# The last two feature blocks of the down product taken by token half, with the first half's norm, scaling and stores ahead of the second half's

## What was changed

In the second pass the last four products are taken in another order: (n, t) = (14, 0), (15, 0), (14, 1), (15, 1), where before it was (14, 0), (14, 1), (15, 0), (15, 1). So the first half of the tokens is complete after i = 29. The statistics of products 28 and 29 are issued inside product 30, after its matmul f = 14, and that of product 30 inside product 31, at the same place. ScalarE computes the first half's scale ahead of the square of product 30. VectorE scales the first half in two groups: ten blocks between the additions of products 29 and 30, and six blocks after the addition of product 30. The second half's 16 scalings come last. The stores of the second pass are 32 of 256 KB (one half of a block each, 2 KB runs in each partition), where they were 16 of 512 KB. `final` now handles one half; the first pass calls it twice and otherwise keeps its work and order.

```diff
--- before.py
+++ after.py
@@ -1172,6 +1172,10 @@
 
     GUB = (4, 0, 2, 6)
 
+    def spot(p, i):
+
+        return (14 + i % 2, (i - 28) // 2) if p and i >= 28 else (i // 2, i % 2)
+
     def on_gpsimd(e):
         def feed_to(a, b):
             for i in range(a, b):
@@ -1251,10 +1255,11 @@
                     if n == 8:
                         e.wait_ge(u_mm, 176)
                     e.dma_start(out=X3[n], in_=k.X2[1, n]).then_inc(x3_ld[n], 16)
-                for n in range(16):
-                    e.wait_ge(y_sc, 16 + n + 1)
-                    e.dma_start(out=k.y[1, n], in_=X3[n]).then_inc(s_y, 16)
-        e.wait_ge(s_y, 256)
+                for t in range(2):
+                    for n in range(16):
+                        e.wait_ge(y_sc, 16 + 16 * t + n + 1)
+                        e.dma_start(out=k.y[1, n, :, tsl(t)], in_=X3[n][:, tsl(t)]).then_inc(s_y, 16)
+        e.wait_ge(s_y, 512)
 
     def on_tensor(e, last_values, last_stat):
         def memory():
@@ -1285,7 +1290,7 @@
                     m.then_inc(m_mm, 1)
 
         def down_stat(p, j):
-            n, t = j // 2, j % 2
+            n, t = spot(p, j)
             e.wait_ge(d_sq, 32 * p + j + 1)
             e.matmul(out=bank(6 + t), lhsT=ones, rhs=sq[j % 4], start=n == 0, stop=n == 15).then_inc(d_st, 1)
 
@@ -1438,7 +1443,7 @@
                 if i == 0:
                     xo_stat(p, 31)
             for i in range(32):
-                n, t = i // 2, i % 2
+                n, t = spot(p, i)
                 if i >= 4:
                     e.wait_ge(d_x3, 32 * p + i - 3)
                 else:
@@ -1449,11 +1454,15 @@
                     if n == 0 and f >= 42:
                         e.wait_ge(a_act, 88 * p + 2 * f + t + 1)
                     m = e.matmul(out=bank(i % 4), lhsT=place(("d", p, n, f // 16))[:, f % 16, :], rhs=act(f)[:, tsl(t)], start=f == 0, stop=f == NFC - 1)
+                    if p and i == 30 and f == 14:
+                        down_stat(1, 28)
+                        down_stat(1, 29)
+                    if p and i == 31 and f == 14:
+                        down_stat(1, 30)
                 m.then_inc(d_mm, 1)
-                if i >= 2:
+                if 2 <= i < (30 if p else 32):
                     down_stat(p, i - 2)
-        for j in (30, 31):
-            down_stat(1, j)
+        down_stat(1, 31)
 
     def on_scalar(e, last_norm):
         def inv(src, dst, scale, power):
@@ -1498,7 +1507,7 @@
             e.activation(out=sq[i % 4], in_=X1[:, n, tsl(t)], func=AF.Square).then_inc(w_sq, 1)
 
         def scale_down(p, t):
-            e.wait_ge(d_st, 32 * p + 31 + t)
+            e.wait_ge(d_st, 62 + 2 * t if p else 31 + t)
             inv(bank(6 + t), rs[:, tsl(t)], 1.0 / D, 0.5).then_inc(f_rs, 1)
             e.wait_ge(f_rs, 2 * p + t + 1)
 
@@ -1570,13 +1579,14 @@
                 e.activation(out=sq[i % 2], in_=bank(GUB[i % 4]), func=AF.Silu).then_inc(g_si, 1)
             e.wait_ge(a_act, 88 * p + 88)
             for i in range(32):
-                n, t = i // 2, i % 2
+                n, t = spot(p, i)
+                if p and i == 30:
+                    scale_down(1, 0)
                 e.wait_ge(d_x3, 32 * p + i + 1)
                 if i >= 4:
                     e.wait_ge(d_st, 32 * p + i - 3)
                 x3 = XB[n % 4] if p == 0 else X3[n]
                 e.activation(out=sq[i % 4], in_=x3[:, tsl(t)], func=AF.Square).then_inc(d_sq, 1)
-        scale_down(1, 0)
         scale_down(1, 1)
 
     def on_vector(e, last_take, last_finish):
@@ -1586,10 +1596,15 @@
                 e.wait_ge(m_mm, h + 1)
                 e.tensor_tensor(out=xkT[:, h, :], in0=bank(4 + h % 2)[:, 0:MEM], in1=rsm, op=ALU.mult).then_inc(m_ev, 1)
 
-        def final(p, n, src, scale):
-            for t in range(2):
-                m = e.scalar_tensor_tensor(out=src[:, tsl(t)], in0=src[:, tsl(t)], scalar=cols[:, C_GFIN + n:C_GFIN + n + 1], in1=scale[:, tsl(t)], op0=ALU.mult, op1=ALU.mult)
-            m.then_inc(y_sc, 1)
+        def final(n, t, src, scale):
+            return e.scalar_tensor_tensor(out=src[:, tsl(t)], in0=src[:, tsl(t)], scalar=cols[:, C_GFIN + n:C_GFIN + n + 1], in1=scale[:, tsl(t)], op0=ALU.mult, op1=ALU.mult)
+
+        def final_half(t, a, b):
+
+            e.wait_ge(f_rs, 3 + t)
+            e.wait_ge(d_sq, 62 + 2 * t)
+            for n in range(a, b):
+                final(n, t, X3[n], rs).then_inc(y_sc, 1)
 
         def query(p, t, h):
             q = 8 * p + 4 * t + h
@@ -1647,9 +1662,10 @@
                     n = (i - 6) // 5
                     e.wait_ge(rs3_ld, 16)
                     e.wait_ge(yc_ld[n % 4], 16 * (n // 4 + 1))
-                    final(0, n, YC[n % 4], rs3)
+                    final(n, 0, YC[n % 4], rs3)
+                    final(n, 1, YC[n % 4], rs3).then_inc(y_sc, 1)
             for i in range(32):
-                n, t = i // 2, i % 2
+                n, t = spot(p, i)
                 e.wait_ge(d_mm, 32 * p + i + 1)
                 if p == 0:
                     e.wait_ge(xb_ld[n % 4], 16 * (n // 4 + 1))
@@ -1658,10 +1674,11 @@
                     e.wait_ge(x3_ld[n], 16)
                     x3 = X3[n]
                 e.tensor_tensor(out=x3[:, tsl(t)], in0=bank(i % 4), in1=x3[:, tsl(t)], op=ALU.add).then_inc(d_x3, 1)
-        e.wait_ge(f_rs, 4)
-        e.wait_ge(d_sq, 64)
-        for n in range(16):
-            final(1, n, X3[n], rs)
+                if p and i == 29:
+                    final_half(0, 0, 10)
+                if p and i == 30:
+                    final_half(0, 10, 16)
+        final_half(1, 0, 16)
 
     return on_gpsimd, on_sync, on_tensor, on_scalar, on_vector
```

## The computation

```python
D_MODEL, BATCH, SEQ, NORM_EPS = 2048, 8, 2048, 1e-6
FFN_HIDDEN = 5632

def rms_norm(x, g, eps=NORM_EPS):
    xf = x.astype(jnp.float32)
    y = xf * lax.rsqrt(jnp.mean(xf * xf, axis=-1, keepdims=True) + eps)
    return (y * g.astype(jnp.float32)).astype(x.dtype)

def reference(x, mem, positions, ...):
    ...
        hf = rms_norm(x, g_ffn[layer])
        x = x + (jax.nn.silu(hf @ w_gate[layer]) * (hf @ w_up[layer])) @ w_down[layer]

    return rms_norm(x, g_final)
```

## Baseline

| what | value |
|---|---|
| time before, median of 3 runs | 3748.24 us (3745.97 to 3749.47) |
| profiled execution: its own time | 3766.62 us |
| profiled execution: span of the slowest core (core 2) | 3764.8 us |
| spans of the 8 cores in it | 3727.8 to 3764.8 us |
| granted TensorE clock, by core | 0.965 to 0.975 |
| PE busy over the span | 3482.2 us (92%) |
| DVE busy over the span | 1285.9 us (34%) |
| ACT busy over the span | 1042.5 us (28%) |
| matmuls of the down product (L1451, both passes) | 614.2 us, 379 ns each |

### Its profile

How to read it: one execution, slowest core, us unless ns; L and a number is a source line. 1 busy time by engine, 2 the same in 40 slices (tenths; PEclk the granted TensorE clock), 3 DMA queues, 4 the chain that set the end, 5 groups by cost and what they waited for, 6 DMA issues and landing times.

```text
span 3764.8 us, 44104 instructions; the slowest of 8 cores (3727.8 to 3764.8 us)
## 1 busy us (share of the span) xinstructions
PE 3482.2 (92%) x15693; PEld 1510.9 (40%) x16008; DVE 1285.9 (34%) x1712; ACT 1042.5 (28%) x1543; POOL 451.5 (12%) x643
## 2 busy tenths in 40 slices
PE   6999996887888898989999999999989999999996
PEld 2344442322332233534444444444434444444443
DVE  3575422454544463133233331001133333331002
ACT  4401114665755674351000000001351000000000
POOL 1133311111101101120000000000020000000000
PEclk9999998998987899999999999999999999999998
DMA  8345456446344336755444446665556555555443
GB/s 145 57 106 110 94 140 134 76 72 107 66 87 66 63 62 160 161 125 109 75 79 79 79 73 146 133 125 122 137 130 137 101 104 108 107 94 152 77 77 109
DMA packets 291065, 393.90 MB, mean 105 GB/s; under 512 B 176675, under 2 KB 204323, under 8 KB 290084
## 3 DMA queue, kind: packets, MB, share of 16 engines
q0 software_dynamic: 73520, 233.40, 34.7%
q1 hardware_dynamic: 217334, 157.67, 16.4%
HBM read 474.35 MB, written 78.14 MB: 147 GB/s over the span
## 4 chain that ended last, share of the span: by engine, by line
PE 74%; DMA 5%; DVE 2%; ACT 1%; issue 1%; POOL 0%; another core or an unknown queue 0%; DVEq 0%; ACTq 0%; SPq 0%; POOLq 0%
PE psA L1451 16%; PE psB L1436 8%; PE psA L1436 8%; PE psA L1429 8%; PE psB L1429 8%; PE psA L1384 6%; DMA arena<-arena 5%; PE psB L879 3%; PE psB L864 3%; PE psA L845 3%; PE psB L867 3%; PE psA L831 2%; PE psA L848 2%; PE psA L1362 1%; PE psA L1315 1%
## 5 line engine op out<-in xcount | busy, mean ns | idle before, releaser
L1451 PE MATMUL psA<-arena 128*128 128x512 bf16 x2761 | 614.2, 379 | 3.0
L1075 POOL DMA_DIRECT2D arena<-wst x328 | 173.9, 536 | 1981.1 <-PE psA L1451 517.0
L1451 PEld LDWEIGHTS psA<-arena 128*128 128x128 bf16 x2816 | 275.5, 98 | 332.3
L1436 PE MATMUL psB<-arena 128*128 128x512 bf16 x1381 | 316.3, 379 | 1.5
L1436 PE MATMUL psA<-arena 128*128 128x512 bf16 x1380 | 316.3, 379 | 1.5
L1429 PE MATMUL psA<-arena 128*128 128x512 bf16 x1380 | 316.1, 379 | 1.4
L1429 PE MATMUL psB<-arena 128*128 128x512 bf16 x1378 | 316.0, 379 | 1.5
L933 ACT ACTIVATE arena<-psA 128x1024 bf16<-128x1024 f32 x256 | 261.7, 1022 | 166.5 <-PE psA L848 164.7
L924 ACT ACTIVATE arena<-psA 128x1024 bf16<-128x1024 f32 x256 | 261.9, 1023 | 133.1 <-PE psA L831 109.9
L1660 DVE TENSOR_TENSOR arena<-psA,arena 128x512 f32<-128x512 f32 x64 | 44.2, 691 | 574.5 <-PE psA L1451 565.7
L879 PE MATMUL psB<-arena 128*128 128x512 bf16 x506 | 144.1, 396 | 99.1 <-DMA arena<-arena 98.7
(11 more groups left out here) (165 smaller groups left out, 3657.3 us busy)
## 6 DMA issues: line engine op xcount, KB each, us to landing
arena<-wst POOLq DMA_DIRECT2D x296, 512.0 KB, 6.1
arena<-s_x SPq DMA_DIRECT2D x48, 512.0 KB, 6.7
arena<-pst POOLq DMA_DIRECT2D x36, 512.0 KB, 7.4
arena<-xt SPq DMA_DIRECT2D x32, 512.0 KB, 6.0
s_x<-arena SPq DMA_DIRECT2D x64, 256.0 KB, 2.3
y<-arena SPq DMA_DIRECT2D x32, 512.0 KB, 3.9
arena<-wst POOLq DMA_DIRECT2D x32, 384.0 KB, 5.4
arena<-xp POOLq DMA_DIRECT2D x16, 512.0 KB, 51.3
```

The lines of the kernel that those rows point to most:

```text
L1075: e.dma_start(out=ring_place(k, i)[:, 0:n, :], in_=k.wst[k.stream.block(name), :, 0:n, :]).then_inc(k.w_ld[i % RING], 16)
L1436: m = e.matmul(out=bank(b + 1), lhsT=place(("u", p, f))[:, c, :], rhs=H[:, c, tsl(t)], start=c == 0, stop=c == 15)
L1451: m = e.matmul(out=bank(i % 4), lhsT=place(("d", p, n, f // 16))[:, f % 16, :], rhs=act(f)[:, tsl(t)], start=f == 0, stop=f == NFC - 1)
```

## Measured

Run time stayed within half a per cent, down by 0.3%.

The changed kernel took 3736.86 us (median of 8 runs, lowest 3733.55) against 3747.99 us for the kernel before (median of 8, lowest 3745.97): 11.1 us less. The ratio is 0.997, with a 95% interval of 0.9958 to 0.9982, so it is faster, and by less than half a per cent. Some executions of either kernel are disturbed and far longer; the ratio leaves them out, and without them the medians are 3736.5 and 3747.4 us, 10.9 us apart.

The account below looks back on a forecast made before the run. TensorE bounds the kernel until its last down product, then a serial tail with stores at the transfer limit. The end moves from 3764.8 to near 3752.8, 12.0 us saved: 3736.2 us predicted, between 3732.0 and 3741.0.

Parts of the forecast that it names:

- The room beside the products: Until the last down product: VectorE waits 9.02 us of each 9.66 us product, so scalings and stores fit beside the last two.
- When the first scale is ready: In the product starting at 3713.7: statistics 3.3 us in, done about 3717.6; table load and pair give the scale about 3720.5.
- TensorE's stand: Inside the last product: ten scalings delay product 30's addition and square, so TensorE waits about 1.6 us.
- The second scale: After the last product, ending at 3735.1: one pair without a table load gives the scale at 3738.8, 0.3 us earlier.
- The scalings: VectorE's tail after the last product: 10.6 us of scaling left, where 32 scalings took 21.3 us.
- The end of the stores: After the second scale: 4.2 MB at about 375 GB/s take 11.2 us, plus 2.8 around them; end near 3752.8.
- The way in which it could have failed: Last stores: 2 KB runs at half the rate, 4.2 MB in 22 us, time about 3747 us; same 0.06, slower 0.02.

Follow-up runs that it names:

- the regrouped scalings: The changed kernel with its first-half scalings split 5 and 11 about the addition of product 30, in place of 10 and 6; ratio to the kernel before 0.9973.

## Afterwards

### Why the prediction was right

The main cause: half of the last scalings and half of the last stores, 16 scalings of 0.665 us and 4.2 MB, now run while TensorE does the last two down products. Both had to move. The tail is taken from VectorE's addition for product 29, the third last, to the end of the span, as a median over the eight cores. In the kernel before it took 50.64 us. With the first half's scalings put back behind the last product, and its early scale kept, it took 47.16 us; with the scalings early but their stores held back 52.30; with both early 38.90. The timed kernel went from 3747.99 to 3736.86 us.

Point by point:

- **The room beside the products.** The prediction rested on VectorE's 9.02 us of idle time in a product of 9.66. The room was there: the first group of ten scalings ran from 3700.48 to 3707.2 and the group of six from 3707.71 to 3711.8, all ahead of the addition at 3715.53, and the matmuls beside them had a granted clock of 1.00 (the 2.4 GHz level). The ten did overrun the addition of product 30, and that has its price below.
- **When the first scale is ready.** Forecast 6.8 us after the start of product 30, from statistics at 3.3, a load of 1.28, Ln 0.69 and Exp 0.63. Measured 6.8 (3693.69 to 3700.48). The Trainium skill, "ScalarE: Activation LUTs", section "What ACT_TABLE_LOAD costs", gives 1283 ns for the load and a further 1380 ns of drain, 2.66 us in all. The trace agrees on the load (1.28) and shows no drain behind it: Ln began at 3698.90, 0.02 us after the load ended. The load began 0.08 us after the end of the statistic that it waited for, so none is seen ahead of it either. The load is on the path: scale, ten scalings, addition of product 30, square and TensorE's stand follow one upon the other. A drain of 1.38 us would have made the stand longer by about as much (an estimate from the page's figure and that order), and the forecast, which left it out, would have been too low.
- **TensorE's stand.** Forecast 1.6 us inside the last product, because ten scalings delay the addition of product 30 and with it the square that a statistic waits for. The cause was right: with five scalings ahead of the addition the statistic had no idle time before it and the last addition came 1.85 us earlier. The size was a little low: TensorE sat idle for 1.71 us, and the stop cost the last addition 1.85, in place of 1.6. With 0.43 of statistics brought forward, the last addition is 2.28 us later than before, where the prediction had 2.0.
- **The second scale.** Forecast 0.3 us earlier than before (0.4 by its own times), measured 0.04 later (25.38 against 25.34). From the last addition to the first scaling it takes 3.67 us now and 5.91 before, since table load and first pair are gone from that stretch: 2.24 saved, and 2.28 paid in TensorE's stand and the statistics. This part of the change nets to nothing.
- **The scalings.** 21.29 to 10.69 us, where the forecast had 10.6.
- **The end of the stores.** Forecast 14.0 us from the second scale to the end, measured 13.5 (25.38 to 38.90); 25.3 before. The prediction held that the transfers are at their limit in the tail, at 384 GB/s. That they bound the tail as much as VectorE does is right: with the stores held back VectorE was done at 36.07 and the transfers ended at 52.30, at a share of 1.03 to 1.06. But 384 is no fixed limit. In the kernel before, core 4 moved 363 GB/s while its neighbour, core 5, stored too, and 418 once that was done; the window of 384 was read on core 2, whose neighbour's stores ran out in the middle of it. That 375 GB/s fitted the last 4.2 MB (376 to 380 in the 10 us from 1.6 us after the second scale on, on every core) owes something to bursts too short for neighbours to hold each other up for long, and the prediction didn't count on that.
- **The way in which it could have failed.** Stores of 2 KB runs at half the rate of 4 KB runs would have eaten the gain. They are slower, but by 4% on a core whose neighbour wasn't storing (381 to 383 against 394 to 400 GB/s) and by 2% for two neighbours together (705 to 724 against 722 to 735). With that part of the change alone the end came 0.45 us later in the median, and 0.44 and 0.22 sooner on the two cores whose neighbours stood as far apart as before. The Trainium skill, "DMA: Bandwidth & Descriptors", section "Specifications", puts the smallest transfer that reaches line rate at 512 B. The two sizes here are both above it and are near each other, though not equal.

The sum: 12.0 us forecast, 11.7 us between the traces, 11.1 us between the timed medians. The time of 3736.2 us forecast and 3736.86 measured lie 0.7 us apart, and seven of the eight timed runs of the changed kernel lie anywhere between 3733.55 and 3739.44, so part of that closeness is luck. Two steps were off and cancel: the second scale came 0.4 us later than forecast, 0.3 of it from TensorE, and the stores were done 0.5 sooner after it. What is left of the difference is where the forecast started: on core 2, whose tail of 50.96 us was 0.3 above the median of the eight.

### What to carry to other kernels

A tail of the form "normalise, scale, store" behind the last product can start for a part of the tokens as soon as their last block is done; order the last blocks so that one part is complete early. Count such a tail for every engine and for the transfers: here VectorE produced the stores at 394 GB/s, a pace that a core kept up with while its neighbour wasn't storing (394 to 400) and fell behind beside a storing neighbour (360 to 370). With only the scale computed early the tail was 3.5 us shorter, with the scalings moved and their stores not it was 1.7 us longer, and with both moved 11.7 us shorter. When work is put into an engine's idle time, size each group so that it ends before the next step that the bounding engine waits for: with ten scalings ahead of the addition the last product ended 1.85 us later than with five, which caused no stand. And when cores store at the same time, look at the neighbour's trace before putting a slow transfer down to the kernel.

### What the runs showed of the hardware

- Two neighbouring cores (0 and 1, 2 and 3, 4 and 5, 6 and 7) share what they can store. In the kernel before, a core that stored before its neighbour did moved 394 to 400 GB/s, which is VectorE's pace; the two together moved 722 to 735, so 360 to 370 each; and core 4, with its neighbour done, moved 418. Core 7 moved 414 to 422 from 3732 us until its last scaling while cores 1 and 3, of other pairs, were storing. The spans of a trace are taken to start together, which no run shows by itself; that the rates fall some us after the neighbour's first store and rise about its end, in all four pairs, bears it out.
- Stores of 2 KB runs were 4% slower than those of 4 KB on a core alone in its pair (381 to 383 against 394 to 400 GB/s) and 2% slower for two neighbours together (705 to 724 against 722 to 735).
- The order of the stores matters too, but only between neighbours. With half stores block by block, the last 8.4 MB took 24.9 us from the first store's issue to the end (26.16 to 51.09). With all of the first half ahead of all of the second they took 25.9 us when issued as VectorE scaled them (21.28 to 47.16) and 26.1 us when the first 16 were held and issued in one go (26.20 to 52.30). A core whose neighbour wasn't storing moved 380 to 384 GB/s in all three. Two neighbours together moved 705 to 724 block by block, 672 to 717 in the second case and 663 to 678 in the third. What makes that order slower wasn't tried and stays open.
- The steps of the compute engines repeat to 0.03 us over the eight cores and over the runs, while whole runs differ by several microseconds: a change of 0.05% such as the regrouped scalings can be read from a stretch of the trace, but not from the times.
